# Gate phase of the first pass over U: ScalarE takes finished groups before weighting, VectorE makes hot rows one step earlier

## The diff under test

In ScalarE's loop the taking of finished groups (those of step j - 2) moves from behind the weighting of step j to in front of the copy of the dots of step j. In VectorE's loop the hot rows of step j + 1, in place of those of step j, are made before the low part of U tile j + 3; those of the first step of the loop, if it has any, are made ahead of it.

```diff
@@ search_stage, ScalarE
             for j in range(last_step + 1):
                 if j + 2 < NT:
                     round_u(j + 2)
+                for g in gates_at.get(j - 2, ()):
+                    take_gates(g)
                 if j < NT:
                     lay_dots(j)
...
                 for g in gates_at.get(j, ()):
                     weigh(g)
-                for g in gates_at.get(j - 2, ()):
-                    take_gates(g)
@@ search_stage, VectorE
             dve.wait_ge(laid, 2)
+            assert at_step[0] <= min(gates_at)
+            for g in gates_at.get(at_step[0], ()):
+                make_hot(g)
             for j in range(at_step[0], last_step + 1):
-                for g in gates_at.get(j, ()):
+                for g in gates_at.get(j + 1, ()):
                     make_hot(g)
                 step()
```

## What the kernel has to compute

```python
s = jnp.einsum('thcd,hcnd->thcn', q, lp['peer_keys']).astype(jnp.float32)
sv, si = lax.top_k(s, PEER_TOPK)
...
e = i1 * N_KEYS + i2
gate = jax.nn.softmax(cv, -1)
act = jax.nn.gelu(jnp.einsum('td,thkd->thk', hb, lp['peer_u'][e]).astype(jnp.float32))
return jnp.einsum('thk,thkd->td', (gate * act).astype(hb.dtype), lp['peer_v'][e])
```

## Baseline

| what | value |
|---|---|
| median of 3 runs (lowest to highest) | 2851.32 us (2846.69 to 2855.38) |
| profiled execution: its own time, its span | 2850.82 us, 2849.0 us |
| granted TensorE clock, mean | 0.939 |
| TensorE busy | 2557.2 us, 90% |
| VectorE, ScalarE, GpSimd busy | 50%, 37%, 31% |
| stretch 1400 to 1500 us (pass over U, no gates yet): TensorE | 98.14 us busy, 686 matmuls |
| stretch 1400 to 1500 us: VectorE, ScalarE | 95.38 us, 42.45 us |
| gate groups taken by ScalarE | 32, from 1633.2 to 1808 us |

### Its profile

How to read it: one execution, slowest core, us unless ns; L and a number is a source line. 1 busy time by engine, 2 the same in 40 slices (tenths; PEclk the granted TensorE clock), 3 DMA queues, 4 the chain that set the end, 5 groups by cost and what they waited for, 6 DMA issues and landing times. The chain is left out here.

```text
span 2849.0 us, 51519 instructions
## 1 busy us (share of the span) xinstructions
PE 2557.2 (90%) x20574; PEld 2158.9 (76%) x20574; DVE 1438.1 (50%) x3163; ACT 1047.8 (37%) x1851; POOL 890.6 (31%) x782
## 2 busy tenths in 40 slices
PE   7986887997857998799999888799999999999999
PEld 6985874885536978799999877676777777777768
DVE  3356444315744223479999855344444444444444
ACT  2123111124622120234444466544444444445442
POOL 0000000000000000001111455477777777777740
PEclk9988997996877999999999999899999999999999
DMA  3210002422111121155656544799999999999961
GB/s 120 82 35 22 4 5 89 126 73 89 47 50 67 53 89 30 60 179 184 185 183 184 154 163 173 278 342 338 341 350 344 363 337 364 341 339 344 367 234 48
DMA packets 208071, 511.23 MB, mean 179 GB/s; under 512 B 31970, under 2 KB 100322, under 8 KB 206370
## 3 DMA queue, kind: packets, MB, share of 16 engines
q1 hardware_dynamic: 151522, 340.04, 35.6%
q0 software_dynamic: 56320, 167.98, 16.1%
HBM read 463.49 MB, written 48.56 MB: 180 GB/s over the span
## 5 line engine op out<-in xcount | busy, mean ns | idle before, releaser
L2368 POOL TENSOR_TENSOR wide<-wide,sif 128x2048 f32<-128x2048 f32 (+1 forms) x10 | 52.7, 5266 | 1557.4 <-DVE wide L2484 1557.4
L2627 POOL DMA_INDIRECT dots<-dots,place x320 | 368.7, 1152 | 125.7 <-issue 97.2
L2631 POOL DMA_INDIRECT v_row<-in_peer_v,expert x320 | 364.2, 1138 | 97.5 <-issue 97.5
L2765 DVE TENSOR_TENSOR v_lo<-v_raw,v_hi 128x1024 fp32r<-128x1024 f32 x128 | 157.2, 1228 | 370.7 <-ACT v_hi L2711 370.7
L2233 PE MATMUL ps<-h_hi,u_hi 128*128 128x320 f32 x1024 | 321.3, 314 | 12.1 <-DVE u_lo L2390 12.1
L2233 PE MATMUL ps<-h_lo,u_hi 128*128 128x320 f32 x1024 | 317.3, 310 | 0.0
L2233 PE MATMUL ps<-h_hi,u_lo 128*128 128x320 f32 x1024 | 317.1, 310 | 0.0
L2653 PE MATMUL ps<-h_hi,u_hi 128*128 128x256 f32 x1024 | 299.4, 292 | 11.4 <-DVE u_lo L2760 11.4
L2653 PE MATMUL ps<-h_lo,u_hi 128*128 128x256 f32 x1024 | 291.1, 284 | 0.0
L2653 PE MATMUL ps<-h_hi,u_lo 128*128 128x256 f32 x1024 | 290.8, 284 | 0.0
L2653 PEld LDWEIGHTS ps<-h_hi,u_hi 128*128 128x128 f32 x1024 | 196.7, 192 | 86.7 <-issue 70.0
(11 more groups left out here) (497 smaller groups left out, 5302.1 us busy)
## 6 DMA issues: line engine op xcount, KB each, us to landing
u_raw<-in_peer_u SPq DMA_DIRECT2D x256, 512.0 KB
v_raw<-in_peer_v SPq DMA_DIRECT2D x128, 512.0 KB, 6.1
dots<-dots SPq DMA_DIRECT2D x128, 160.0 KB, 1.8
g<-gate_matrix SPq DMA_DIRECT2D x32, 512.0 KB, 9.9
wt<-in_w_in SPq DMA_DIRECT2D x24, 512.0 KB, 3.6
pages<-in_cmp_pages SPq DMA_DIRECT2D x64, 128.0 KB, 2.0
kv_pages<-in_sel_pages SPq DMA_DIRECT2D x64, 128.0 KB, 2.0
wt<-in_w_zg SPq DMA_DIRECT2D x16, 512.0 KB, 3.6
```

Of the source, the lines that this page charges most:

```text
L2368: nc.gpsimd.tensor_tensor(hot4, hot4, which, ALU.mult).then_inc(numbered, 1)
L2627: nc.gpsimd.indirect_dma_start(dots[:, s:s + 1], None, dots_flat, bass.IndirectOffsetOnAxis(f.place[:, s:s + 1], 0)).then_inc(d_got[s % SL ...
L2631: nc.gpsimd.indirect_dma_start(v_row(s), None, v_rows, bass.IndirectOffsetOnAxis(f.expert[:, s:s + 1], 0)).then_inc(v_got[s % SLOTS], 16)
L2765: nc.vector.tensor_tensor(v_lo[:, j % 2], v_raw[:, j % RV], v_hi[:, j % 2].bitcast(F32), ALU.subtract).then_inc(v_parted, 1)
```

## Measured

Change in run time: -1.2%.

| | before | after |
|---|---|---|
| median (lowest to highest), 4 runs each | 2849.01 us (2846.05 to 2855.38) | 2816.2 us (2802.59 to 2824.15) |
| ratio, 95% interval | | 0.9883 [0.9858, 0.9908] |
| profiled execution, its span | 2849.0 us | 2813.0 us |
| pass over U, first to last start of its `h_hi,u_hi` matmuls | 1224.4 to 1803.1: 578.7 us | 1221.4 to 1763.5: 542.1 us |
| gate matmuls, first to last start | 1621.5 to 1805.4: 183.9 us | 1624.0 to 1765.8: 141.8 us |

The kernel is faster by 1.2%, 33 us by the ratio. Of the 36.0 us between the two profiled spans the pass over U accounts for 36.6. The stages before it took 3.0 us less and the expert stage after it 4.0 us more, which about cancel.

What follows compares the result with a forecast made beforehand. TensorE was held back by waits between ScalarE and VectorE in the gate phase. Its work fills 131 of 170 us, so ideally 39 us return; about a quarter off leaves 30 us: 2821 us, range 2809 to 2838.

Steps and rivals of the forecast that it cites:

- a ring of ScalarE and VectorE: Gate phase beside the pass over U: ScalarE waits for hot rows VectorE makes after the low part, 48.9 us over the window.
- TensorE becomes the bound, narrowly: Gate phase after the change: TensorE needs 18.3 us per three steps with four groups, ScalarE 17.5 us.
- The sum: Three steps with four groups: ScalarE 3 x (1.06 + 0.44) + 4 x (1.28 + 1.98), TensorE 3 x 3.5 + 4 x 1.95.
- 3.5 us for a U tile: TensorE's time for 24 matmuls, from 686 matmuls in 98.14 us outside the gate phase.
- 39 us to be had in the window, a little more outside it: Ideal gain between 1630 and 1800 us, plus a little from the few gate groups outside.
- The reckoning: TensorE's own work between 1630 and 1800 us: 21.4 U tiles and 28.9 gate groups, 75 + 56 = 131 us of 170.
- A quarter off, for 30 us in all: Gain cut by about a quarter for ScalarE nearly as full, gate matrix stores and the start of the phase.
- ScalarE's fullness: Gate phase: ScalarE nearly as full as TensorE, one of three reasons for taking off about a quarter.
- the stores of the gate matrix: Gate phase: one of three reasons for taking off about a quarter; no size of its own.
- The start of the phase: Start of the gate phase: hot rows now precede a low part, one of three reasons for taking off about a quarter.
- The later stage keeps the gain: Stage after the gate phase: TensorE-bound, so it was said to keep the gain; no size given.
- The road to a slower kernel: Two groups taken (3.96 us) before the dots hold TensorE in eight steps: about 2883 us; chance of slower by over 0.3% 0.02.

## Looking back

### Why the prediction was right, and which terms were off

**What bounded the phase.** The prediction said that TensorE was starved by a ring of ScalarE and VectorE: after rounding a U tile, ScalarE waited some 2 us for hot rows which VectorE made behind the low part. This was right and is the main cause of the gain. Waits of ScalarE's weighting for VectorE's hot rows from 1600 to 1812 us (us in total, times, longest), before and then with the change:

```profile
ACT wide L2325 <- DVE wide L2497: 53.5, 30, 2.3
```

```profile
ACT wide L2325 <- DVE wide L2497: 0.9, 1, 0.9
```

Two more kernels break the ring in different ways. With VectorE's hot rows a step earlier and nothing else, the ratio to the kernel before was 0.9894 [0.9877, 0.9912]. With ScalarE's earlier taking alone it was 0.9882 [0.9866, 0.9899], though VectorE still made its rows late, since ScalarE then spent the wait taking a group. The change with both stands at 0.9883 [0.9858, 0.9908]. The halves are two cures for one wait, which the prediction did not say: it spoke as if one removed the wait and the other filled time.

**TensorE becomes the bound, narrowly.** TensorE does: in 120 us of the phase it was busy for 120.00 us and ScalarE for 107.29. Narrowly is less right. The sum was 18.3 us for TensorE and 17.5 us for ScalarE in each three steps. By the 925 matmuls of those 120 us, three steps with four groups (136 matmuls) took 17.6 us, and ScalarE was busy for 15.8 of them. The sum added up durations that overlap at their ends in the rows, by 0.1 to 0.2 us for each of ScalarE's instructions and more for a gate group of TensorE. Its 3.5 us for a U tile is also the pace of the whole 100 us, since 98.14 us for 686 matmuls give 3.43.

With one half alone TensorE was busy for 115.5 or 116.2 us of 120 and did 5% fewer matmuls than with both. In the pass over U the second half was worth 4.5 us (546.6 us with VectorE's part, 542.1 with both) or, with the late start described below taken away, 6.9 us (543.8 with ScalarE's part, 536.9 with both and VectorE held back once). Each half alone was worth 32 to 35 us.

**39 us to be had in the window, a little more outside it.** About right. From GpSimd's first row to the last gate matmul the phase took 35.8 us less, and 39.5 us less where the late start was taken away. The reckoning took the pace of U tiles from a stretch without gates, and not TensorE's idle time, and this mattered: only 27.7 of the 160 us from 1640 to 1800 were idle before. Another 14 us or so lay in busy time, as 909 matmuls were shown busy for 132.3 us and take 117.9 at the pace after (120 / 925 each).

Part of the 14 us is the clock. Of TensorE's two levels, 1.2 and 2.4 GHz, the changed kernel had the upper one in all of 1640 to 1760 us (granted clock 1.00), the kernel before a mean of 0.94 over its 160 us. In the kernel before, the clock fell after a wait of 2.60 us (granted clock 0.50 from 1695.0 to 1697.5 us), and a gate group of 16 matmuls took 3.75 us there against 1.95 us once it had risen (start, duration, what [idle before]):

```profile
1691.80 2.99 PE L2271 MATMUL ps<-wide 128*128 128x128 f32 x16 [2.60 <-ACT wide L2325]
1695.61 3.75 PE L2271 MATMUL ps<-wide 128*128 128x128 f32 x16 [0.82 <-ACT g L2337]
...
1702.83 1.95 PE L2271 MATMUL ps<-wide 128*128 128x128 f32 x16
```

And the two stretches (us, busy time and instructions of TensorE, its weight loads, VectorE, ScalarE and GpSimd, granted clock, DMA share, GB/s):

```profile
1690.00:1700.00 10.00, 7.38 (x37) 7.14 (x38) 6.81 (x16) 6.74 (x16) 4.76 (x5) 0.66 0.20 69
1700.00:1715.00 15.00, 13.84 (x101) 13.34 (x99) 6.72 (x12) 10.52 (x15) 8.76 (x12) 1.00 0.73 255
```

As an estimate, a clock of 0.94 in place of 1.00 over 160 us is worth at most 0.06 x 160 = 9.6 us. The rest of the 14 us lies in busy time at the full clock, and may be an artefact of how the ends of matmuls are modelled; the runs do not settle it.

**A quarter off, for 30 us in all.** The amount was near enough (33 us by the ratio), but its reasons were partly wrong, so that some of the nearness is luck. No cost of ScalarE's fullness or of the stores of the gate matrix shows: ScalarE's wait for U tiles rose from 6.2 to 12.3 us, and TensorE was still busy for all of the 120 us. The start of the phase did cost, as the prediction feared, but not through the low part, for which TensorE waited no longer than before (22.5 us over the pass, 26.9 before). VectorE now makes the hot rows of three groups, a low part and the rows of a fourth group without a pause. Meanwhile GpSimd, which makes four of the first group's rows on the other side, ran one instruction of 5.46 us where the median is 0.60:

```profile
1616.48 5.46 POOL L2379 TENSOR_SCALAR wide<-slots,picked 128x128 f32<-128x128 f32 x1
```

```profile
1616.78 1.21 DVE L2497 TENSOR_TENSOR wide<-slots,picked 128x1024 f32<-128x1024 f32 x1
1617.91 1.10 DVE L2499 TENSOR_SCALAR wide<-slots,picked 128x128 f32<-128x128 f32 x4
1618.94 1.21 DVE L2390 TENSOR_TENSOR u_lo<-u_raw,u_hi 128x1024 fp32r<-128x1024 f32 x1
1620.07 1.21 DVE L2497 TENSOR_TENSOR wide<-slots,picked 128x1024 f32<-128x1024 f32 x1
1621.21 1.10 DVE L2499 TENSOR_SCALAR wide<-slots,picked 128x128 f32<-128x128 f32 x4
```

The first gate matmul came 12.5 us after GpSimd's first row in place of 6.2. Holding VectorE back for 0.77 us, until GpSimd had finished the first group, restored the 6.2 us and took 5.2 us off the pass over U (one profile each). The kernel then had a ratio of 0.9846 [0.982, 0.9871] to the one before; this overlaps the interval of the change without the wait, so the total does not prove the further gain.

The Trainium skill, SBUF — State Buffer, section Who interferes with whom, says that a VectorE instruction with two inputs in SBUF (the core's working memory) contends with a GpSimd instruction that reads SBUF. It calls the port pair that the two share an exclusive lock. The trace agrees in that GpSimd is slowed many times over, from 0.60 us (median) to 5.46 (longest). But 5.46 us is more than any one instruction of VectorE took beside it (1.21 us), so if it is this lock, GpSimd stayed out for several of them in a row. That it is the ports, the runs do not show; they show that VectorE's work at that moment is the cause, since the pause of 0.77 us undid it.

**The later stage keeps the gain.** Not fully shown. The expert stage took 933.8 us against 929.8. It took 933.3 us with VectorE's part alone, 938.5 with ScalarE's alone and 939.6 with VectorE held back, so in all four profiles with a faster gate phase it was 4 to 10 us longer than in the one before. The change touches nothing in it. The pass over U, too, began at different times for a reason ahead of the change, at 1213.0 to 1226.2 us in the five profiles. No run tells why either moved; it stays open, and it is why the halves are better compared by the pass than by the total.

**The road to a slower kernel** was that taking two groups in front of the copy of the dots holds TensorE up. It did not: TensorE is busy for all of the 120 us, in which such steps occur.

### What to carry to other kernels

When two engines wait on each other in program order, ask which instruction could fill the wait before asking which could come sooner: here either one broke the ring, and with one done the other was worth 4.5 to 6.9 us of the pass in place of 32 to 35. Price the gain by the pace that the bounding engine reaches where nothing starves it, not by its idle time: here the idle time was 27.7 us of the 42 that the same matmuls took less. When VectorE is given work ahead of time, look at what GpSimd has to finish in that same moment.

### What the runs showed of the hardware

TensorE, kept waiting, was also slower while it worked: after a wait of 2.60 us the granted clock was 0.50 (1695.0 to 1697.5 us) and 16 gate matmuls took 3.75 us, against 1.95 at a granted clock of 1.00.

VectorE's unbroken work slows GpSimd well beyond one instruction. The same comparison of 128x128 took 0.60 us at the median. In the kernel before, the first two of the phase took 2.58 and 2.40 us beside VectorE's hot rows, and the next two 0.60 us each, as VectorE paused. In the changed kernel, where VectorE went on, the third took 5.46 us and the fourth 1.99. It goes the other way too. VectorE's 128x2048 comparison (64x2048 in the last two) took 2.28 us at the median and 6.71 us where GpSimd's 5.54 us multiplication ran beside it, in the kernel before:

```profile
1594.84 2.28 DVE L2484 TENSOR_TENSOR wide<-cjf,iota 64x2048 f32<-64x2048 f32 x1
1597.04 1.21 DVE L2390 TENSOR_TENSOR u_lo<-u_raw,u_hi 128x1024 fp32r<-128x1024 f32 x1
1598.17 6.71 DVE L2484 TENSOR_TENSOR wide<-cjf,iota 64x2048 f32<-64x2048 f32 x1
```

```profile
1597.19 5.54 POOL L2368 TENSOR_TENSOR wide<-wide,sif 64x2048 f32<-64x2048 f32 x1 [61.43 <-DVE wide L2484]
```

The long one began 0.98 us after GpSimd's and ended 2.15 us behind it (1604.88 and 1602.73), which is about its own length, as if it had stood still meanwhile. Whoever sees one instruction of VectorE or GpSimd many times longer than its kind should look at the other engine's row of the same moment.
